# Strassen's seven block products in the feed-forward down product of a transformer kernel

## The chip, the cores and the metric

The kernel runs on one core of one Trainium2 chip. The metric is the device time of one execution in microseconds (us); the median over runs counts.

## What is computed

The reference applies two layers of one block family and two of another to x [256 tokens, 1024]. Eight times in it stands a gated feed-forward with an inner width of 2816, in single precision:

```python
def swiglu_ffn(h, w_gate, w_up, w_down):
    return (jax.nn.silu(h @ w_gate) * (h @ w_up)) @ w_down
...
        x = x + 0.5 * swiglu_ffn(rms_norm(x, ffn1_norm[l]), ffn1_w_gate[l], ffn1_w_up[l], ffn1_w_down[l])
```

Between them stand mixers (convolution, pooling, attention; a gated token mixer; a recurrence) that the change leaves alone. The change concerns the last product of each feed-forward: A [256 tokens, 2816] by w_down [2816, 1024].

## The kernel before

**Three products.** Every large product is made of two-part numbers: an operand is split into a high part (fp32r, a rounded copy) and a low part (the rest), and high by high, high by low and low by high are added up in PSUM (`three_products`, L187). Weights arrive in units of 128 x 1024. A unit goes through a ring of six places: SyncE loads `raw` once `w_lo` of the unit six before it is made (L778), ScalarE copies it to `w_hi` (L790, or L175 outside the loops), VectorE subtracts to `w_lo` (L799, L182), TensorE uses both and raises `unit_used`.

**One feed-forward stage** (`ffn_stage`, L737) runs over 22 inner tiles t of 128. For each tile `pe_step` (L969) makes the gate product and the up product from one unit each (`hidden`, L946: eight matmuls of 512 columns at L939, eight of 256 at L943) and then `add_down` (L961) for the tile before: four quarters (two token tiles by two halves of 512 output columns), three matmuls each, L188 to L190, added up in banks 0 to 3 through the whole stage. Banks 4 to 7 hold the gate and up products of even and odd tiles.

In between, for each tile: ScalarE copies half of the gate bank (L810), VectorE adds the other (`add_gate`, L884), GpSimd multiplies by the row scale (L851), ScalarE makes silu (L815), GpSimd multiplies again (L856), ScalarE and VectorE add up the up product (L820, L890), VectorE multiplies the two (`make_gated`, L897) and splits the result into `g_hi` (L902) and `g_lo` (L904). Each engine works through its own list in the order written (`act_step`, `dve_step`, `pool_step`); nothing is reordered at run time.

At the end of the stage the last tile's down product gives the four quarters one after the other (L1016), and a `Join` (L296) adds them to x, transposes x on TensorE (`turn`, L378) and makes the two parts of the next stage's input. A layer's join can also multiply by a row before adding (`square_y`, `gain_y`).

Of the kernel before, what the change touches and what calls it, by code (L numbers as in the profile page):

```python
# [6 lines left out]
F32 = mybir.dt.float32  # L7
# [5 lines left out]
P = 128  # L13
# [5 lines left out]
FT = DFF // P  # L19
UNIT = 1024  # L20
RING = 6
AHEAD = 4
BEFORE = 2
HALF = 512
# [51 lines left out]
class Core:  # L76
# [4 lines left out]
    def __init__(self, nc, ctx, dram):  # L81
# [18 lines left out]
        self.g_hi = sb("g_hi", [P, 2, S], F32R)  # L100
        self.g_lo = sb("g_lo", [P, 2, S], F32R)
# [15 lines left out]
        self.up_sum, self.gated = pair(2, 0), pair(2, 1)  # L117
# [8 lines left out]
        self.first_unit = 0  # L126
        self.units = dram["w"].shape[0]
# [23 lines left out]

    def next_gain(self):

        place = self.work[:, 18 + self.gain_loads % 2, :]
        self.gain_loads += 1
        return place, self.gain_loads

    def load_unit(self, sp, n):
        if n >= self.units:
            return  # L160
        if n >= RING:
            sp.wait_ge(self.lo_ready, n - RING + 1)
        sp.dma_start(self.raw[:, n % RING, :], self.dram["w"][n, :, :]).then_inc(self.landed[n % RING], 16)
# [23 lines left out]
def three_products(nc, out, stat_hi, stat_lo, mov_hi, mov_lo, first, last):  # L187
    nc.tensor.matmul(out, stat_hi, mov_hi, start=first, stop=False)  # L188
    nc.tensor.matmul(out, stat_hi, mov_lo, start=False, stop=False)  # L189
    return nc.tensor.matmul(out, stat_lo, mov_hi, start=False, stop=last)  # L190


def unit_there(c, pe, n):
    pe.wait_ge(c.lo_ready, n + 1)
# [53 lines left out]
def banks(c):  # L248
    return lambda t, h: c.bank[2 * t + h][:, :]

# [45 lines left out]
class Join:  # L296
# [12 lines left out]
    def __init__(self, c, gain_col, by=None, sources=None, row=None, post=None, start=False, spread=True,  # L309
# [37 lines left out]
        self.turned = 0  # L347

# [132 lines left out]
    def first_half_scalar(self, act):  # L481

        if self.squared:
            return
        self.square(act)
        self.square(act)
# [6 lines left out]
    def scalar(self, act):  # L493
# [27 lines left out]
        if self.post is not None:  # L521
# [4 lines left out]
            c.split_hi(act, self.first_unit + AHEAD)  # L526
# [77 lines left out]

    def vector(self, dve):
# [6 lines left out]
        while self.row is not None and self.y_gained < 4:  # L612
            i = self.y_gained
            dve.wait_ge(s["y_squares"].sem, s["y_squares"].at(i + 1))
            if self.order[i][1] == 1:
                self.mean_y(dve, i)
            self.gain_y(dve)
            if self.waiting and self.order[i] == (0, 1):
                self.add_y(dve)
# [24 lines left out]
        else:  # L644
# [6 lines left out]
            for t in range(NT):  # L651
# [3 lines left out]
                c.split_lo(dve, self.first_unit + BEFORE + 1 + t)  # L655
# [81 lines left out]
def ffn_stage(c, join, out, aside=None):  # L737

    nc = c.nc
    count = 3 * FT
    late = join.post is not None
    first = join.take_units(count)
    down = [c.bank[i] for i in range(4)]
    gate = [c.bank[4], c.bank[5]]
    up = [c.bank[6], c.bank[7]]  # L750
    s = c.marks("ffn_", {"half_copied": 2 * FT, "gate_made": FT, "gate_scaled": FT, "silu_ready": FT,
                         "silu_scaled": FT, "product": 3 * FT, "gated_ready": FT})
    quad = out.s["quad"]
    out.quarters = [(quad.sem, quad.at(q + 1)) for q in range(3)] + [(c.unit_used, first + count)]
    LOOPS = (FT - 4) // 2
# [4 lines left out]
    def gate_unit(t):  # L760
        return 3 * t - 1 if t else 0

    def down_unit(f):

        return 3 * f + (6 if late and f == 0 else 4)

    def used_value(i, m):
        return first + m + 1 if i is None else i * RING + (first + m + 1)

    def value(name, i, k, per=1):  # L770
        return s[name].at(k) if i is None else i * 2 * per + s[name].at(k)

    def sync(sp):
        with sp.Fori(0, count // RING) as i:
            for j in range(RING):
                n = first + RING + j
                sp.wait_ge(c.lo_ready, i * RING + (n - RING + 1))
                sp.dma_start(c.raw[:, n % RING, :], c.dram["w"][bass.ds(i * RING + n, 1), :, :]  # L778
                             .rearrange("o p n -> p (o n)")).then_inc(c.landed[n % RING], 16)
        out.load(sp)  # L780

    def hi_units(act, i, ms):
        for m in ms:
            n = first + m
            if i is None:
                c.split_hi(act, n)
                continue
            act.wait_ge(c.landed[n % RING], i * 16 + 16 * (n // RING + 1))
            act.wait_ge(c.unit_used, i * RING + (n - RING + 1))
            nc.scalar.activation(c.w_hi[:, n % RING, :], c.raw[:, n % RING, :], ACT.Copy).then_inc(c.hi_ready, 1)  # L790

    def lo_units(dve, i, ms):
        for m in ms:
            n = first + m
            if i is None:
                c.split_lo(dve, n)
                continue
            dve.wait_ge(c.hi_ready, i * RING + n + 1)
            nc.vector.tensor_tensor(c.w_lo[:, n % RING, :], c.raw[:, n % RING, :],  # L799
                                    c.w_hi[:, n % RING, :].bitcast(F32), ALU.subtract).then_inc(c.lo_ready, 1)  # L800

    def new_units(t):

        if late and t < 2:
            return (5 + t,)
        return (3 * t + 1, 3 * t + 2, 3 * t + 3) if t else ()

    def gate_half(act, i, t):
        act.wait_ge(c.unit_used, used_value(i, gate_unit(t)))
        nc.scalar.activation(c.gate_sum[:, t % 2, :], gate[t % 2][:, S:2 * S],  # L810
                             ACT.Copy).then_inc(s["half_copied"].sem, 1)

    def make_silu(act, i, t):
        act.wait_ge(s["gate_scaled"].sem, value("gate_scaled", i, t + 1))
        nc.scalar.activation(c.silu[:, t % 2, :], c.gate_scaled[:, t % 2, :],  # L815
# [2540 lines left out]
```

## Time and profile before

| | |
|---|---|
| median of 3 runs | 2153.45 us (2152.34 to 2154.03) |
| profiled execution, first to last instruction | 2149.8 us |
| left around the profiled span, against the median | 3.65 us |
| TensorE (PE) busy | 2112.0 us, 98% |
| VectorE (DVE) | 1512.8 us, 70% |
| ScalarE (ACT) | 1144.4 us, 53% |
| GpSimd (POOL) | 366.7 us, 17% |
| chain that ended last | PE 86%, DVE 7%, ACT 4% |

The page has one time for the profiled execution, its span; the runs are timed from outside it, and the difference of 3.65 us is what lies around. PE is a matmul, PEld a weight load beside it. A "mean ns" of a matmul is its latency; matmuls overlap, so their rate is read from the starts of successive ones. When two instructions of one engine follow each other directly, the next begins slightly before the one before ends.

### The profile page before, as it was taken

How to read it: one execution, taken by the hardware profiler on the slowest of the kernel's cores; microseconds unless marked ns; L12 is line 12 of the kernel's file. 1: busy time of each engine (PE TensorE's matmuls, PEld its weight loads, DVE VectorE, ACT ScalarE, POOL GpSimd, SP SyncE). 2: the span in 40 equal slices, each digit the busy share in tenths (PEclk: the TensorE clock that was granted, in tenths of full speed). 3: DMA queues.
4: the chain of work that ended last, by engine and by line, in shares of the span. 5: the costliest groups of instructions: out<-in, count | busy, mean ns of one | idle time of the engine just before them, and what ended most of it. 6: DMA issues, size and time to landing. Idle time of an engine off the chain costs nothing.

```text
span 2149.8 us, 39015 instructions
## 1 busy us (share of the span) xinstructions
PE 2112.0 (98%) x13570; PEld 1799.7 (84%) x13570; DVE 1512.8 (70%) x2382; ACT 1144.4 (53%) x1951; POOL 366.7 (17%) x462
## 2 busy tenths in 40 slices
PE   8999999999999999999999999999999999999998
PEld 7888888888888788888888988888888777868887
DVE  6666976667667966667667767667766787677666
ACT  5455755446456755455455445546545454355445
POOL 1111211112111211112111002111111202301111
PEclk9999999999999999999999999999999999999999
DMA  6655435555555345546556554556565453036653
GB/s 253 197 183 184 147 120 201 197 190 172 198 182 193 119 146 194 197 167 197 197 182 226 187 185 162 181 196 205 208 197 183 152 176 103 14 109 203 197 181 128
DMA packets 104401, 376.70 MB, mean 175 GB/s; under 512 B 11764, under 2 KB 12276, under 8 KB 104180
## 3 DMA queue, kind: packets, MB, share of 16 engines
q1 hardware_dynamic: 104308, 375.42, 52.0%
q8 instruction: 63, 1.03, 0.2%
q14 instruction: 30, 0.25, 0.0%
HBM read 373.29 MB, written 1.05 MB: 174 GB/s over the span
## 4 chain that ended last, share of the span: by engine, by line
PE 86%; DVE 7%; ACT 4%; issue 1%; POOL 1%; DMA 1%; SPq 0%; DVEq 0%; POOLq 0%; ACTq 0%
PE bank L939 27%; PE bank L943 14%; PE bank L188 13%; PE bank L189 13%; PE bank L190 13%; DVE w_lo L182 2%; ACT act L478 1%; PE bank L1222 1%; ACT w_hi L175 1%; DVE act L588 1%; PE bank L2215 0%; PE bank L388 0%; PE bank L2205 0%; DVE x L573 0%; ACT work L440 0%
## 5 line engine op out<-in xcount | busy, mean ns | idle before, releaser
L939 PE MATMUL bank<-act,w_hi 128*128 128x512 f32 x2816 | 704.4, 392 | 4.1 <-DVE work L884 2.2
L939 PEld LDWEIGHTS bank<-act,w_hi 128*128 128x128 f32 x2816 | 514.7, 188 | 107.9 <-DVE act L588 4.2
L799 DVE TENSOR_TENSOR w_lo<-raw,w_hi 128x1024 fp32r<-128x1024 f32 x432 | 502.8, 1219 | 4.3 <-issue 1.0
L790 ACT ACTIVATE w_hi<-raw 128x1024 fp32r<-128x1024 f32 x432 | 425.0, 1050 | 2.3
L943 PEld LDWEIGHTS bank<-act,w_lo 128*128 128x128 f32 x2816 | 384.1, 190 | 27.7
L943 PE MATMUL bank<-act,w_lo 128*128 128x256 f32 x2816 | 392.5, 282 | 0.0
L890 DVE TENSOR_TENSOR work<-bank,work 128x256 f32<-128x256 f32 x176 | 74.6, 424 | 376.8 <-ACT work L820 376.8
L182 DVE TENSOR_TENSOR w_lo<-raw,w_hi 128x1024 fp32r<-128x1024 f32 x248 | 294.6, 1219 | 57.3 <-ACT w_hi L175 57.2
L851 POOL TENSOR_TENSOR work<-work,rb 128x256 f32<-128x256 f32 x176 | 129.6, 737 | 1037.9 <-DVE work L884 1037.9
L188 PE MATMUL bank<-w_hi,g_hi 128*128 128x512 f32 x704 | 277.0, 394 | 0.9
L189 PE MATMUL bank<-w_lo,g_hi 128*128 128x512 f32 x704 | 275.9, 392 | 0.0
L190 PE MATMUL bank<-w_hi,g_lo 128*128 128x512 f32 x704 | 274.0, 389 | 0.0
L175 ACT ACTIVATE w_hi<-raw 128x1024 fp32r<-128x1024 f32 x248 | 250.8, 1051 | 43.2 <-PE bank L190 36.5
L810 ACT ACTIVATE work<-bank 128x256 f32<-128x256 f32 x176 | 67.3, 382 | 307.7 <-PE bank L943 307.2
L815 ACT ACTIVATE work<-work 128x256 f32<-128x256 f32 x176 | 73.4, 417 | 282.9 <-POOL work L851 282.7
L188 PE MATMUL bank<-w_hi,act 128*128 128x512 f32 x496 | 198.1, 399 | 2.5 <-DVE act L2738 1.4
L190 PE MATMUL bank<-w_hi,act 128*128 128x512 f32 x496 | 193.4, 390 | 0.0
L189 PE MATMUL bank<-w_lo,act 128*128 128x512 f32 x496 | 193.2, 390 | 0.0
L190 PEld LDWEIGHTS bank<-w_hi,g_lo 128*128 128x128 f32 x704 | 132.2, 188 | 28.9
L188 PEld LDWEIGHTS bank<-w_hi,g_hi 128*128 128x128 f32 x704 | 132.8, 189 | 25.1 <-DVE w_lo L182 2.1
L189 PEld LDWEIGHTS bank<-w_lo,g_hi 128*128 128x128 f32 x704 | 132.9, 189 | 21.1
L856 POOL TENSOR_TENSOR work<-work,rb 128x256 f32<-128x256 f32 x176 | 129.9, 738 | 91.5 <-ACT work L815 91.5
(286 smaller groups left out, 2206.3 us busy)
## 6 DMA issues: line engine op xcount, KB each, us to landing
raw<-w_dram SPq DMA_DIRECT2D x680, 512.0 KB, 4.4
work<-rows_dram SPq DMA_DIRECT2D x13, 512.0 KB, 6.1
work<-rrows_dram SPq DMA_DIRECT2D x5, 512.0 KB, 4.0
x<-x_dram SPq DMA_DIRECT2D x2, 512.0 KB, 3.8
out<-x SPq DMA_DIRECT2D x4, 256.0 KB, 2.0
work<-work SPq DMA_DIRECT2D x2, 504.0 KB
work<-g_dram SPq DMA_DIRECT2D x1, 640.0 KB, 9.7
work<-dist_dram SPq DMA_DIRECT2D x2, 256.0 KB, 4.9
```

What stands on the lines that cost most here:

```text
L175: self.nc.scalar.activation(self.w_hi[:, n % RING, :], self.raw[:, n % RING, :], ACT.Copy).then_inc(self.hi_ready, 1)
L182: self.nc.vector.tensor_tensor(self.w_lo[:, n % RING, :], self.raw[:, n % RING, :], self.w_hi[:, n % RING, :].bitcast(F32), ALU.subtract). ...
L188: nc.tensor.matmul(out, stat_hi, mov_hi, start=first, stop=False)
L189: nc.tensor.matmul(out, stat_hi, mov_lo, start=False, stop=False)
L190: return nc.tensor.matmul(out, stat_lo, mov_hi, start=False, stop=last)
L790: nc.scalar.activation(c.w_hi[:, n % RING, :], c.raw[:, n % RING, :], ACT.Copy).then_inc(c.hi_ready, 1)
L799: nc.vector.tensor_tensor(c.w_lo[:, n % RING, :], c.raw[:, n % RING, :], c.w_hi[:, n % RING, :].bitcast(F32), ALU.subtract).then_inc(c.lo_ ...
L851: nc.gpsimd.tensor_tensor(c.gate_scaled[:, t % 2, :], c.gate_sum[:, t % 2, :], c.rb[:, :], ALU.mult).then_inc(s["gate_scaled"].sem, 1)
L856: nc.gpsimd.tensor_tensor(c.silu_scaled[:, t % 2, :], c.silu[:, t % 2, :], c.rb[:, :], ALU.mult).then_inc(s["silu_scaled"].sem, 1)
L890: nc.vector.tensor_tensor(c.up_sum[:, p, :], up[p][:, 0:S], c.up_sum[:, p, :], ALU.add).then_inc(s["product"].sem, 1)
L939: nc.tensor.matmul(bank[:, :], c.w_hi[:, slot(m), k * P:(k + 1) * P], c.act[:, k, :, :], start=k == 0, stop=False)
L943: return nc.tensor.matmul(bank[:, 0:S], c.w_lo[:, slot(m), k * P:(k + 1) * P], c.act_hi[:, k, :], start=False, stop=k == KT - 1)
```

## The change

The 22 inner tiles are taken in eleven pairs ("duos"). A duo's down product has 2 x 2 blocks of A (token tile by inner tile) and 2 x 2 blocks of w_down (inner tile by output half): eight block products before, seven after, by Strassen's scheme with shared sums. Six products of each duo go to their own banks P1, P3 to P7 in the loop. The seventh, A12 by the right half of the odd tile's weights, waits: its parts of A are kept for all eleven duos, and at the end of the stage five units ("rights") are loaded once more and multiplied into P1.

Sums of weights (four of 128 x 512 per duo) and sums of A's blocks (four of 128 x 128) are made by GpSimd. A third weight operand per duo is split like a unit. The gate and up products share banks 4 and 6. At the end three quarters come from VectorE sums of the banks while TensorE works on the deferred product, and the fourth is bank 1. A stage has 71 units instead of 66.

```diff
-        self.g_hi = sb("g_hi", [P, 2, S], F32R)
-        self.g_lo = sb("g_lo", [P, 2, S], F32R)
+        self.late_parts = sb("late_parts", [P, 8 * P], F32R)
...
-    count = 3 * FT
+    last = DUOS - 1
+    count = 6 * DUOS + DUOS // 2
...
+    def act_parts(act, i, p):
+        hi_right_part(act, i, p)
+        hi_late(act, i, p)
+        hi_right(act, i, p)
+        hi_third(act, i, p, used(right_unit(p - 1)) if p else None)
+
+    def act_step(act, i, p):
+        t = 2 * p
+        gate_half(act, i, t, gate_bank(t))
+        hi_unit(act, i, gate_unit(t + 2))
         make_silu(act, i, t)
+        up_half(act, i, t, up_bank(t))
+        hi_unit(act, i, gate_unit(t + 2) + 1)
+        hi_early(act, i, p)
+        gate_half(act, i, t + 1, gate_bank(t + 1))
+        hi_unit(act, i, gate_unit(t + 3))
+        make_silu(act, i, t + 1)
+        up_half(act, i, t + 1, up_bank(t + 1))
+        hi_unit(act, i, gate_unit(t + 3) + 1)
+        hi_left(act, i, p)
...
+    def sums_of_left(pool, i, p):
...
+        nc.gpsimd.tensor_tensor(T1, right(m, c.raw), left(m, c.raw), ALU.subtract).then_inc(s["pooled"].sem, 1)
...
+        nc.gpsimd.tensor_tensor(right(m, c.raw), left(n, c.raw), right(m, c.raw),
+                                ALU.subtract).then_inc(s["pooled"].sem, 1)
+
+    def second_sum(pool, i, p):
+        nc.gpsimd.tensor_tensor(T2, left(right_unit(p), c.raw), T1, ALU.subtract).then_inc(s["pooled"].sem, 1)
+
+    def right_sum(pool, i, p):
...
+        nc.gpsimd.tensor_tensor(right(n, c.raw), T2, right(n, c.raw), ALU.subtract).then_inc(s["pooled"].sem, 1)
+
+    def difference(pool, i, p):
...
+        nc.gpsimd.tensor_tensor(S3, A11, A21, ALU.subtract).then_inc(s["pooled"].sem, 1)
+
+    def late_sums(pool, i, p):
+        pool.wait_ge(s["gated"].sem, value("gated", i, 2 * p + 2, 2))
+        nc.gpsimd.tensor_tensor(S1, A21, A22, ALU.add).then_inc(s["pooled"].sem, 1)
...
+        nc.gpsimd.tensor_tensor(S2, S1, A11, ALU.subtract).then_inc(s["pooled"].sem, 1)
...
+        nc.gpsimd.tensor_tensor(S4, A12, S2, ALU.subtract).then_inc(s["pooled"].sem, 1)
...
+    def pool_step(pool, i, p):
+        t = 2 * p
         scale_gate(pool, i, t)
         scale_silu(pool, i, t)
+        difference(pool, i, p)
+        if p:
+            sums_of_left(pool, i, p)
...
+        scale_gate(pool, i, t + 1)
+        if 0 < p < last:
+            second_sum(pool, i, p)
+        scale_silu(pool, i, t + 1)
+        if 0 < p < last:
+            right_sum(pool, i, p)
+        if p < last:
+            late_sums(pool, i, p)
+
+    def lend_lo(pool, q):
...
+        nc.gpsimd.tensor_tensor(c.w_lo[:, n % RING, :], c.raw[:, n % RING, :], c.w_hi[:, n % RING, :].bitcast(F32),
+                                ALU.subtract).then_inc(s["pooled"].sem, 1)
...
+    def dve_parts(dve, i, p):
+        lo_right_part(dve, i, p)
+        lo_late(dve, i, p)
+        lo_unit(dve, i, right_unit(p))
+        lo_third(dve, i, p)
+
+    def dve_step(dve, i, p):
+        t = 2 * p
         add_gate(dve, i, t)
+        lo_unit(dve, i, gate_unit(t + 2))
         add_up(dve, i, t)
         make_gated(dve, i, t)
+        lo_unit(dve, i, gate_unit(t + 2) + 1)
+        lo_early(dve, i, p)
+        add_gate(dve, i, t + 1)
+        lo_unit(dve, i, gate_unit(t + 3))
+        add_up(dve, i, t + 1)
+        make_gated(dve, i, t + 1)
+        lo_unit(dve, i, gate_unit(t + 3) + 1)
+        lo_unit(dve, i, left_unit(p))
...
+    def pe_step(pe, i, p):
+        for e in range(2):
+            t = 2 * p + e
+            pe.wait_ge(s["gate_made"].sem, value("gate_made", i, t, 2))
+            hidden(pe, i, gate_unit(t), gate_bank(t))
+            pe.wait_ge(s["up_made"].sem, value("up_made", i, t, 2))
+            hidden(pe, i, gate_unit(t) + 1, up_bank(t))
+            if e == 0:
+                left_products(pe, i, p - 1)
+            else:
+                right_products(pe, i, p - 1)
```

`left_products` makes P1 and P7 (six matmuls of 512 columns), `right_products` P6, P5, P4 and P3 (twelve); the deferred product at the end is 33 matmuls. `hi_late` and `lo_late` split the 128 x 512 of S1, S2, S4 and A22 after the sum S4; `hi_right` waits for `right_sum`, `hi_third` for `second_sum`, `hi_left` for the second of `sums_of_left`. In the first duo all four weight sums stand at the head of GpSimd's list, ahead of the wait for the rows. In the last duo VectorE makes S1, S2 and S4, `hi_left`, `hi_right` and two splits of reloaded units stand ahead of the odd tile's steps, and GpSimd makes the low parts of two reloaded units (`lend_lo`).

## Rows read from the trace of the kernel before

**Rows 1.** The page: busy time of TensorE, its clock and the traffic in 40 slices.
```profile
PE 2112.0 (98%) x13570; PEld 1799.7 (84%) x13570; DVE 1512.8 (70%) x2382; ACT 1144.4 (53%) x1951; POOL 366.7 (17%) x462
...
PEclk9999999999999999999999999999999999999999
...
GB/s 253 197 183 184 147 120 201 197 190 172 198 182 193 119 146 194 197 167 197 197 182 226 187 185 162 181 196 205 208 197 183 152 176 103 14 109 203 197 181 128
```

**Rows 2.** Waits of TensorE: us in total, times, longest; the largest of a feed-forward.
```profile
PE bank L939 <- DVE work L884: 2.2, 2, 1.1
```

**Rows 3.** Timeline of TensorE, one inner tile: start us, us, what.
```profile
82.14 0.40 PE L188 MATMUL bank<-w_hi,g_hi 128*128 128x512 f32 x1
...
84.89 1.98 PE L939 MATMUL bank<-act,w_hi 128*128 128x512 f32 x8
...
87.66 2.00 PE L939 MATMUL bank<-act,w_hi 128*128 128x512 f32 x8
...
90.45 0.40 PE L188 MATMUL bank<-w_hi,g_hi 128*128 128x512 f32 x1
```

**Rows 4.** Groups of VectorE by shape: count | busy us, mean ns | idle before.
```profile
L799 DVE TENSOR_TENSOR w_lo<-raw,w_hi 128x1024 fp32r<-128x1024 f32 x432 | 502.8, 1219 | 4.3 <-issue 1.0 <-ACT w_hi L790 0.6
...
L897 DVE TENSOR_TENSOR work<-work 128x256 f32<-128x256 f32 x176 | 74.9, 426 | 16.7 <-POOL work L856 8.6 <-DVE work L890 0.5
...
L884 DVE TENSOR_TENSOR work<-bank,work 128x256 f32<-128x256 f32 x176 | 74.3, 422 | 42.6 <-ACT work L810 42.4
...
L2996 DVE TENSOR_TENSOR act<-work,act 128x512 fp32r<-128x512 f32 x8 | 5.2, 684 | 0.0
```

**Rows 5.** The same for ScalarE and GpSimd.
```profile
L790 ACT ACTIVATE w_hi<-raw 128x1024 fp32r<-128x1024 f32 x432 | 425.0, 1050 | 2.3
...
L815 ACT ACTIVATE work<-work 128x256 f32<-128x256 f32 x176 | 73.4, 417 | 282.9 <-POOL work L851 282.7
...
L820 ACT ACTIVATE work<-bank 128x256 f32<-128x256 f32 x176 | 66.9, 380 | 91.1 <-PE bank L943 91.1
...
L2948 ACT ACTIVATE act<-work 128x512 fp32r<-128x512 f32 x8 | 4.6, 615 | 0.0
...
L851 POOL TENSOR_TENSOR work<-work,rb 128x256 f32<-128x256 f32 x176 | 129.6, 737 | 1037.9 <-DVE work L884 1037.9
```

**Rows 6.** GpSimd's L2344, all and the two from 1866: ns min/median/max; timelines.
```profile
L2344 POOL TENSOR_TENSOR work<-work,const x20: 1263/1274/2307, 1805.2 to 1874.5; 128x512 f32<-128x512 f32 x20
...
L2344 POOL TENSOR_TENSOR work<-work,const x2: 1303/1776/2248, 1866.7 to 1868.0; 128x512 f32<-128x512 f32 x2
...
1866.68 3.52 POOL L2344 TENSOR_TENSOR work<-work,const 128x512 f32<-128x512 f32 x2 [1.30 <-PE bank L2198]
...
1866.96 2.11 DVE L2600 TENSOR_TENSOR work<-work 128x1024 f32<-128x1024 f32 x1
```

**Rows 7.** Timelines of VectorE and GpSimd in a join, from 494 us.
```profile
494.39 1.22 DVE L182 TENSOR_TENSOR w_lo<-raw,w_hi 128x1024 fp32r<-128x1024 f32 x1
...
494.56 1.46 POOL L549 TENSOR_TENSOR small<-small,const 128x1 f32<-128x1 f32 x1 [5.81 <-DVE small L654]
...
496.24 0.55 POOL L549 TENSOR_TENSOR small<-small,const 128x1 f32<-128x1 f32 x1
```

**Rows 8.** Timelines of both engines, where VectorE has one input in PSUM.
```profile
1805.06 1.29 DVE L2355 TENSOR_TENSOR work<-bank,work 128x512 f32<-128x512 f32 x2 [1.25 <-PE bank L2173]
...
1805.24 2.97 POOL L2344 TENSOR_TENSOR work<-work,const 128x512 f32<-128x512 f32 x2 [30.33 <-ACT work L2292]
```

**Rows 9.** Timeline of TensorE at both ends of the second feed-forward stage.
```profile
299.87 2.14 PE L939 MATMUL bank<-act,w_hi 128*128 128x512 f32 x8 [0.30 <-DVE act L588]
...
483.88 0.39 PE L190 MATMUL bank<-w_hi,g_lo 128*128 128x512 f32 x1
...
485.95 2.13 PE L939 MATMUL bank<-act,w_hi 128*128 128x512 f32 x8 [0.23 <-DVE act L588]
```

**Rows 10.** Timelines of GpSimd and VectorE at the head of that stage.
```profile
301.51 1.17 POOL L554 TENSOR_TENSOR small<-small,const 128x1 f32<-128x1 f32 x2 [14.45 <-DVE small L558]
...
304.61 2.36 DVE L182 TENSOR_TENSOR w_lo<-raw,w_hi 128x1024 fp32r<-128x1024 f32 x2 [0.46 <-ACT w_hi L175]
...
307.50 0.73 POOL L851 TENSOR_TENSOR work<-work,rb 128x256 f32<-128x256 f32 x1 [4.82 <-DVE work L884]
```

More of the change, by code:

```diff
@@ L802, in new_units @@
[L802 to L811, printed above, removed]
-    def make_silu(act, i, t):
-        act.wait_ge(s["gate_scaled"].sem, value("gate_scaled", i, t + 1))
-        nc.scalar.activation(c.silu[:, t % 2, :], c.gate_scaled[:, t % 2, :],
-                             ACT.Silu).then_inc(s["silu_ready"].sem, 1)
@@ L849, in scale_gate @@
+        nc.scalar.activation(U1, P1[:, :], ACT.Copy).then_inc(s["high"].sem, 1)
+        hi_unit(act, None, RIGHTS[4])
+        if out.early:
+            out.square(act)
+            out.square(act)
+        else:
+            for _ in range(3):
+                out.square_y(act)
+        act.wait_ge(c.unit_used, first + used(RIGHTS[0]))
+        c.split_hi(act, first + count)
+        c.split_hi(act, first + count + 1)
     def scale_gate(pool, i, t):
[L850 removed]
+        pool.wait_ge(s["gate_made"].sem, value("gate_made", i, t + 1, 2))
@@ new lines, in vector @@
+        lo_unit(dve, None, RIGHTS[4])
+        second_of(dve)
+        third_of(dve)
+        quarter_00(dve)
+        if out.early:
+            fourth_of(dve)
+            out.add_y(dve)
+            quarter_10(dve)
+            out.add_y(dve)
+            quarter_01(dve)
+            out.add_y(dve)
+        else:
+            fourth_of(dve)
+            quarter_01(dve)
+            quarter_10(dve)
+            for _ in range(3):
+                out.take_y(dve)
+        c.split_lo(dve, first + count)
@@ new lines, in tensor @@
+        left_products(pe, None, last)
+        right_products(pe, None, last)
+        first_there(pe)
+        lo_there(pe, None, last, RIGHT)
+        deferred(pe, last, last_hi, last_lo)
+        for n, q in enumerate((1, 0, 2, 3, 4)):
+            m = RIGHTS[q]
+            if q in (0, 3):
+                pe.wait_ge(s["pooled"].sem, s["pooled"].at(LENT + (q == 0)))
+            else:
+                low_there(pe, None, m)
+            deferred(pe, 2 * q, left(m, c.w_hi), left(m, c.w_lo))
+            deferred(pe, 2 * q + 1, right(m, c.w_hi), right(m, c.w_lo), n == 4).then_inc(c.unit_used, 1)
+            if out.early and n == 3:
@@ L1021, in tensor @@
                 out.turn(pe)
-        last.then_inc(c.unit_used, 1)
+                out.turn(pe)
+        if out.early:
+            out.turn(pe)
     return Stage(sync, scalar, vector, gpsimd, tensor)
```

624 lines of the change are left out of this document (436 added, 188 removed).

## The prediction

> **What bounds the kernel now.** I read the page first: TensorE is busy 98% of the span, at a granted clock of nine or more tenths in every slice (the upper of its two levels, 2.4 GHz), and nothing else is above 70% [rows 1]. TensorE's waits inside feed-forward stages come next; the largest group is 2.2 us in all [rows 2]. So these stages run at the pace of matmuls, and the timeline of one tile gives the prices: from gate to up product 87.66 - 84.89 = 2.77 us; from the first down matmul to the next tile's 90.45 - 82.14 = 8.31 us; the down product's twelve matmuls 84.89 - 82.14 = 2.75 us, 0.229 each [rows 3]. A pair of tiles takes 16.6 us. There are 8 stages of 22 tiles (176 instructions of L897 [rows 4]). The second stage goes from 299.87 to 483.88 + 0.23 = 484.11, which is 184.2 us [rows 9].
>
> **What TensorE saves.** Seven block products for eight are three matmuls fewer per pair: 3 x 11 x 8 = 264, at 0.229 us 60.5 us, or 7.6 per stage. In the loop a pair costs it 4 x 2.78 + 18 x 0.229 = 15.24 us; the 33 deferred matmuls, 7.6 us, come at the end. That helps only while the others deliver a pair in less than 15.24, and break-even with the deferred work is near 15.9.
>
> **What the others get.** Per pair: VectorE makes seven splits of 128 x 1024 (six before), 1.22 us each, two products of 0.43, splits of 256, 512 and 128 columns (0.43, 0.68 and, on the line through these, 0.30), and four adds from PSUM of 0.42 [rows 4]: 12.5 us. ScalarE has seven high parts of 1.05, four copies of 0.38, two silus of 0.42, small parts of about 1.3 (0.62 for 512 columns) [rows 5]: 11.0 us. Both fit under 15.24. GpSimd has four scalings of 0.74 as before, and now four weight sums of 128 x 512, 1.27 unhindered [rows 6], and four sums of 128 x 128, 0.47 on the line through 0.74 and 1.27: 9.9 us. Shares alone would let this pass.
>
> **What decides: VectorE and GpSimd don't run side by side.** Before the change they hardly meet: GpSimd scales while VectorE waits for the up product. Elsewhere they meet. GpSimd's L2344 begins at 1866.68 and ends 1.303 later, at 1867.98. VectorE's 128 x 1024 op with two SBUF inputs begins at 1866.96, takes 2.11 instead of some 1.22, and ends at 1869.07: 1.09 after GpSimd's op. GpSimd's second L2344 takes 2.248 instead of 1.263 and ends at 1866.68 + 3.52 = 1870.20, 1.13 after VectorE's [rows 6]. In a join it is the very split that the loop is full of: L182 runs from 494.39 to 495.61, and a one-column GpSimd op started within it takes 1.46 instead of 0.55 [rows 7]. With one input in PSUM, VectorE isn't touched: two L2355 in 1.29 beside GpSimd [rows 8]. So each waits the other out, and the prices in turn are 1.09 for a split (0.13 hidden) and 1.13 for a weight sum (0.14 hidden).
>
> In turn, then, per pair: VectorE 7 x 1.09 + 2 x 0.30 + 0.30 + 0.55 + 0.15 = 9.2; GpSimd 4 x 0.60 + 4 x 1.13 + 4 x 0.33 = 8.2; together 17.5 us on something that they share, above 15.24 and above today's 16.6. This is the floor of a pair.
>
> The Trainium skill says more (SBUF — State Buffer, "Who interferes with whom"): a VectorE instruction with two SBUF inputs and a GpSimd one that reads SBUF take a shared port for the whole instruction, and the later one fully blocks. With whole durations the sum of a pair would be 10.8 + 9.9 = 20.7 us; the rows, with their hidden part, say 17.5. On the order that rule and rows agree.
>
> **The pair laid out.** The lists are in order, so I follow one pair from t = 0, when GpSimd ends S4 of the pair before. ScalarE: late part 0.65, right 1.62, third 2.57 (units back to back begin some 0.1 early). VectorE: third split ends 4.0, `add_gate` 4.4, next split 5.5. GpSimd's scaling waits for that: 6.1. Silu 6.55, second scaling 7.3, gated 7.8, difference 8.3. The pending split 9.4, first weight sum 10.55, early split 10.85, second weight sum 12.0, split 13.1, odd scaling 13.7, silu 14.15, `second_sum` 15.0, scaling 15.8, `right_sum` 17.1 (it stands directly behind, so the product waits), gated 17.4, split 18.5, S1 18.85, left split 19.95, S2 20.3, right part 20.45, S4 20.8. The next pair begins: **20.8 us per pair**. I take this over the floor of 17.5, since dependences leave holes which the floor has none of. TensorE isn't on this path: it would wait some 5.5 us per pair, most of it ahead of the odd gate product, for `add_gate` of the even tile.
>
> **Head of a stage.** GpSimd's roots end at 302.68, and two splits begin at 304.61; before, the first scaling begins at 307.50 [rows 10]. Now four weight sums go first, the splits among them: `right_sum` ends at 309.75, the next split 310.85, the first scaling 311.45. By the same steps the first S4 ends at 322.3, 22.4 after the stage's start. **Middle:** nine periods, 187.2. **Tail**, from the tenth S4: even `add_gate` 4.4, its gated 7.3; weight sums, splits and `hi_right` all stand ahead of the odd gate copy, so `right_sum` 14.1, odd `add_gate` 16.9, silu 19.1, `add_up` behind a reloaded unit's split 21.7; `lend_lo` (128 x 1024 on GpSimd, by the line 2.3) holds from 21.4 to 23.8; gated 24.1, three sums 25.2, third and late split 27.0, twelve matmuls 29.7, 33 deferred 37.3. Say 37.5. A stage: 22.4 + 187.2 + 37.5 = 247.1, against 184.2: +62.9, times eight +503 us.
>
> **What else.** Three quarters are summed, and squared or added, under the deferred matmuls; the gap from the last matmul to the next stage's first is now 484.11 to 485.95, with the last transposes in it [rows 9]. I take 1 us off per stage, bounds 0 and 3: -8. Eight stages load five more units, 8% more bytes of a traffic of 183 to 197 GB/s in their slices, where the first slice has 253 [rows 1], and over a longer stage: nothing; uncovered, five loads would cost some 13 us per stage. A left unit is asked for at t = -0.9 and wanted at 9.4, so loads aren't late. Shared banks 4 and 6 cost nothing by themselves: `add_gate` has the up product and the left products, 4.1 us, as cover, and this cover is what the 20.8 overrun. Reordered units, renamed marks and the new places of quarters issue nothing in the loop.
>
> Sum: 2149.8 + 503 - 8 + 3.65 = **2648 us**. The profiled span stands 3.65 under the median, which I add.
>
> **Rivals.**
> 1. *Tight packing:* the two take turns without holes, between 17.5 and 20 us. At 17.5 a stage is 22.4 + 157.5 + 35 = 214.9, in all +245 - 8: 2391. For it: queues often have something pending. Against: silu and ScalarE's three parts leave both idle.
> 2. *No turns, but a chain:* the turns might belong to L2344's shapes. Then the same list gives 15.65 per pair (GpSimd's 9.9, silu, ScalarE's and VectorE's parts in series), stage 16 + 140.9 + 31 = 187.9, in all +29 - 8: 2175. Against: rows 7 show a plain split doing it.
> 3. *TensorE sets the pace:* no turns, and the wait of `add_gate` is covered. Place: G1 behind the left products; price 7.6 per stage gained; it decides as soon as the others' pair stays under 15.24 us. 2149.8 - 60.5 - 8 + 3.65 = 2085. For it: the shares of 70, 53 and 17% today [rows 1]. Against: it needs both excuses.
> 4. *The clock falls* in TensorE's waits, 10 us or more in a tail. Nothing here shows the lower level: the tenths are nine throughout [rows 1]. Bounds: nothing, or the tail's 45 matmuls at half rate, 10.3 per stage, +82: 2730. The Trainium skill (TensorE: Matmul & The Clock Gate, Part 1) says that an idle TensorE falls to 1.2 GHz; no row here shows it. In the loop the waits would absorb slower matmuls.
>
> **How the numbers follow.** Forecast (20 to 21.5 per pair) 0.62, packing 0.16, chain without turns 0.08, TensorE's pace 0.07, clock 0.07. The range from 2390 (floor) to 2740 (lower clock in the tails) holds the first two and most of the last. About 0.2%, 4 us, is what a measurement of this kernel can tell from no change. Faster comes from rival 3 alone, 0.07; the chain at 2175 is slower still, with 0.02 for its end near no change; slower 0.91.
>
> **What the profile after would show.** L884 to L884 of the same parity 20.8 us apart. Splits with a mean well above 1.22 and maxima near 2.3; weight sums well above 1.27. TensorE busy at some 80% with waits for `add_gate` at the odd gate product, 3 to 4 us each. The three-product matmuls down by 264. Tails with TensorE idle for 10 us ahead of the last twelve matmuls, then 33 without a gap. Wrong would be: splits at 1.22 throughout; a pair at 15.2 to 15.7; GpSimd's ops at 1.27 next to running splits.

## The result, and the profile after

The changed kernel takes **2674.97 us** (median of 4 runs, 2673.91 to 2678.39), the kernel before, run beside it, 2153.57 us (2152.34 to 2154.03). The ratio is 1.2424, with a 95% interval from 1.2406 to 1.2441. The profiled execution spans 2676.6 us, 526.8 more than the span before.

The page after: engines, TensorE's clock and the traffic in 40 slices, and the chain that ended last by engine.

```profile
PE 2230.3 (83%) x13306; PEld 1860.4 (70%) x13306; DVE 1926.7 (72%) x2486; ACT 1357.9 (51%) x2359; POOL 1398.1 (52%) x1158
...
PEclk9998999988988999888998999998989899999998
...
GB/s 213 154 148 141 158 126 149 157 141 152 154 149 148 158 125 150 150 148 145 153 151 170 197 173 142 154 151 143 204 151 149 143 144 144 12 121 162 151 140 122
...
POOL 40%; PE 23%; issue 17%; DVE 11%; ACT 8%; POOLq 1%; ACTq 0%; DMA 0%; DVEq 0%; SPq 0%
```

No engine is above 83% now. TensorE has its 264 instructions fewer (13306, against 13570 in [rows 1]), and yet the end is set by GpSimd's chain: an engine that is busy for 52% of the span holds 40% of the path. Traffic is lower than before although five more units are loaded per stage, and transfers hold 0% of the path: over the whole kernel loads set nothing. The clock, nine tenths throughout in [rows 1], now has eights.

Groups after, by shape (count | busy us, mean ns | idle before, and on what):

```profile
L1157 DVE TENSOR_TENSOR w_lo<-raw,w_hi 128x1024 fp32r<-128x1024 f32 x520 | 717.4, 1391 | 88.4 <-ACT w_hi L922 88.0
L1056 POOL TENSOR_TENSOR work<-work,rb 128x256 f32<-128x256 f32 x176 | 280.5, 1594 | 386.9 <-DVE work L1180 386.9
L1191 DVE TENSOR_TENSOR work<-work 128x256 f32<-128x256 f32 x176 | 167.3, 950 | 80.5 <-POOL work L1061 69.5
...
L1084 POOL TENSOR_TENSOR raw<-work,raw 128x512 f32<-128x512 f32 x88 | 125.1, 1422 | 1.3
...
L1092 POOL TENSOR_TENSOR work<-work 128x128 f32<-128x128 f32 x80 | 108.1, 1351 | 30.0 <-DVE work L1191 30.0
```

These answer to [rows 4, 5]. The split of weights went from 1219 to 1391 ns in the mean. The first scaling, 737 ns before, is 1594. The gated product, 426 before, is 950. The first of the three block sums at a pair's end takes GpSimd 1351 ns, and with nothing beside it such a sum takes 0.46 us (below). The operations that stood in the kernel before have no more data now; what is longer is waiting inside the instruction, as the next rows show.

Timelines after, first GpSimd's and then VectorE's, one pair of inner tiles (start us, us, what):

```profile
81.19 1.64 POOL L1056 TENSOR_TENSOR work<-work,rb 128x256 f32<-128x256 f32 x1 [4.50 <-DVE work L1180]
...
84.63 1.44 POOL L1088 TENSOR_TENSOR work<-work 128x128 f32<-128x128 f32 x1 [0.54 <-DVE work L1191]
...
87.41 1.36 POOL L1073 TENSOR_TENSOR raw<-raw 128x512 f32<-128x512 f32 x1
...
92.36 1.30 POOL L1084 TENSOR_TENSOR raw<-work,raw 128x512 f32<-128x512 f32 x1
...
96.87 0.46 POOL L1096 TENSOR_TENSOR work<-work 128x128 f32<-128x128 f32 x1
101.83 1.64 POOL L1056 TENSOR_TENSOR work<-work,rb 128x256 f32<-128x256 f32 x1 [4.50 <-DVE work L1180]
...
81.03 1.21 DVE L1157 TENSOR_TENSOR w_lo<-raw,w_hi 128x1024 fp32r<-128x1024 f32 x1
...
84.53 1.23 DVE L1157 TENSOR_TENSOR w_lo<-raw,w_hi 128x1024 fp32r<-128x1024 f32 x1
...
87.54 0.41 DVE L1180 TENSOR_TENSOR work<-bank,work 128x256 f32<-128x256 f32 x1
...
92.44 1.50 DVE L1191 TENSOR_TENSOR work<-work 128x256 f32<-128x256 f32 x1 [0.81 <-POOL work L1061]
```

The period of a pair is 101.83 - 81.19 = **20.64 us**. Read the meetings: the split of 81.03 ends at 82.24, and the scaling that began at 81.19 ends 0.59 later, at 82.83. The split of 84.53 ends at 85.76; the 128 x 128 sum begun within it ends at 86.07, 0.31 later. The other way round, GpSimd's L1084 ends at 93.66 and the gated product, begun 0.08 after it, at 93.94. The later one always ends its own work after the earlier one's end. Where nothing runs beside it, the same sum takes 0.46 (at 96.87). `add_gate`, with one input in PSUM, takes 0.41 at 87.54 beside the weight sum of 87.41, as [rows 8] had it.

Busy time of the engines in one pair, after (the stretch is that period):

```profile
81.19:101.83 20.64, 17.09 (x82) 14.45 (x82) 14.72 (x17) 9.91 (x16) 14.48 (x13) 0.92 0.45 152
...
80.00:90.00 10.00, 8.75 (x39) 7.60 (x40) 7.51 (x9) 3.82 (x7) 7.66 (x6) 0.83 0.47 157
90.00:100.00 10.00, 8.34 (x45) 6.85 (x43) 6.57 (x7) 5.45 (x9) 6.81 (x7) 1.00 0.46 155
```

The columns are PE, PEld, DVE, ACT and POOL, then the granted clock. GpSimd is busy for 14.48 us where its operations alone make 9.9, VectorE for 14.72 where they make 12.5: so some 6.8 us of a pair are the two engines waiting each other out, inside instructions that the page counts as busy.

TensorE's waits after (us in total, times, longest), to set beside [rows 2]:

```profile
PE bank L1318 <- DVE work L1180: 288.5, 88, 5.7
PE bank L197 <- DVE late_parts L1170: 85.4, 8, 12.0
...
PE bank L197 <- DVE act L3222: 4.0, 2, 2.1
```

One wait per pair, 3.3 us in the mean, for `add_gate`; and one per stage, 10.7 us, ahead of the last right product. The third line matters in the last experiments.

Both ends of the second stage after (timelines of TensorE, GpSimd and VectorE):

```profile
364.98 1.44 PE L1318 MATMUL bank<-act,w_hi 128*128 128x512 f32 x5 [0.30 <-DVE act L605]
...
572.65 0.46 POOL L1096 TENSOR_TENSOR work<-work 128x128 f32<-128x128 f32 x1
...
594.15 2.34 POOL L1128 TENSOR_TENSOR w_lo<-raw,w_hi 128x1024 fp32r<-128x1024 f32 x1 [1.44 <-ACT w_hi L922]
...
594.56 2.23 DVE L1191 TENSOR_TENSOR work<-work 128x256 f32<-128x256 f32 x1
...
599.60 0.76 PE L197 MATMUL bank<-w_hi,late_parts 128*128 128x512 f32 x1 [10.69 <-DVE late_parts L1170]
...
604.73 0.40 PE L197 MATMUL bank<-third,act 128*128 128x512 f32 x1
...
614.54 1.67 PE L1318 MATMUL bank<-act,w_hi 128*128 128x512 f32 x6
```

From the start to the tenth S4 are 573.11 - 364.98 = 208.1 us; the last deferred matmul ends at 613.11, so the tail is 40.0 and the stage **248.1 us**, against 184.2 in [rows 9]. The first twelve matmuls after the wait start 0.43 apart (599.60 to 604.73), nearly twice the 0.229 of [rows 3]. In the other tails 7 to 12 of the twelve are that slow: they take 4.35 to 5.26 us, 4.95 in the mean, where 2.75 is full speed. The windows of that time and of a later one say why:

```profile
595.00:600.00 5.00, 0.40 (x1) 0.43 (x2) 4.59 (x7) 2.54 (x6) 2.05 (x2) 0.50 0.61 210
...
605.00:610.00 5.00, 5.00 (x24) 4.14 (x23) 4.47 (x8) 3.05 (x6) 0.00 (x0) 1.00 0.54 200
...
1475.90:1480.90 5.00, 5.00 (x24) 4.29 (x23) 3.68 (x10) 4.17 (x13) 1.35 (x3) 0.75 0.26 93
```

TensorE stood still for 10.7 us, the granted clock was 0.50, the lower level of 1.2 GHz, and from 605 on it was back at 2.4. The third line is taken up later: full work in the join behind the fifth stage, at 0.75.

### The profile page after: what moved, and what is told of

Read it like the earlier page. It is cut to its first block, busy times and chain, and to the rows that moved or that the text cites. A ratio compares the mean times of both kernels' runs of the same rounds, so it can differ in the third digit from the quotient of the medians.

```text
span 2676.6 us, 40255 instructions
## 1 busy us (share of the span) xinstructions
PE 2230.3 (83%) x13306; PEld 1860.4 (70%) x13306; DVE 1926.7 (72%) x2486; ACT 1357.9 (51%) x2359; POOL 1398.1 (52%) x1158
## 4 chain that ended last, share of the span: by engine, by line
POOL 40%; PE 23%; issue 17%; DVE 11%; ACT 8%; POOLq 1%; ACTq 0%; DMA 0%; DVEq 0%; SPq 0%
POOL work L1056 10%; PE bank L197 5%; PE bank L198 5%; PE bank L199 5%; POOL work L1061 5%; POOL work L1070 4%; ACT w_hi L922 4%; POOL raw L1073 4%; POOL raw L1084 4%; POOL work L1092 4%; POOL work L1094 4%; POOL work L1077 3%; DVE w_lo L1157 2%; ACT work L966 1%; POOL work L1096 1%
## 5 line engine op out<-in xcount | busy, mean ns | idle before, releaser
L1318 PE MATMUL bank<-act,w_hi 128*128 128x512 f32 x2816 | 813.0, 436 | 289.6 <-DVE work L1180 288.5
L1157 DVE TENSOR_TENSOR w_lo<-raw,w_hi 128x1024 fp32r<-128x1024 f32 x520 | 717.4, 1391 | 88.4 <-ACT w_hi L922 88.0
L1056 POOL TENSOR_TENSOR work<-work,rb 128x256 f32<-128x256 f32 x176 | 280.5, 1594 | 386.9 <-DVE work L1180 386.9
L197 PE MATMUL bank<-w_hi,act 128*128 128x512 f32 x752 | 303.3, 403 | 34.4 <-DVE w_lo L1157 28.1
L198 PE MATMUL bank<-w_lo,act 128*128 128x512 f32 x752 | 295.7, 393 | 0.0
L199 PE MATMUL bank<-w_hi,act 128*128 128x512 f32 x752 | 295.2, 393 | 0.0
L191 DVE TENSOR_TENSOR w_lo<-raw,w_hi 128x1024 fp32r<-128x1024 f32 x184 | 229.6, 1273 | 57.3 <-ACT w_hi L184 57.2
L1191 DVE TENSOR_TENSOR work<-work 128x256 f32<-128x256 f32 x176 | 167.3, 950 | 80.5 <-POOL work L1061 69.5
L197 PEld LDWEIGHTS bank<-w_hi,act 128*128 128x128 f32 x752 | 142.3, 189 | 68.5 <-issue 25.2
L199 PEld LDWEIGHTS bank<-w_hi,act 128*128 128x128 f32 x752 | 142.3, 189 | 31.0
L1061 POOL TENSOR_TENSOR work<-work,rb 128x256 f32<-128x256 f32 x176 | 134.2, 762 | 53.5 <-ACT work L966 53.5
L198 PEld LDWEIGHTS bank<-w_lo,act 128*128 128x128 f32 x752 | 142.6, 190 | 26.1 <-issue 0.7
L197 PE MATMUL bank<-w_hi,late_parts 128*128 128x512 f32 x176 | 72.8, 414 | 85.4 <-DVE late_parts L1170 85.4
L1088 POOL TENSOR_TENSOR work<-work 128x128 f32<-128x128 f32 x88 | 117.0, 1329 | 46.3 <-DVE work L1191 46.3
```

The source lines that it names most:

```text
L191: self.nc.vector.tensor_tensor(self.w_lo[:, n % RING, :], self.raw[:, n % RING, :], self.w_hi[:, n % RING, :].bitcast(F32), ALU.subtract). ...
L1056: nc.gpsimd.tensor_tensor(c.gate_scaled[:, t % 2, :], c.gate_sum[:, t % 2, :], c.rb[:, :], ALU.mult).then_inc(s["gate_scaled"].sem, 1)
L1061: nc.gpsimd.tensor_tensor(c.silu_scaled[:, t % 2, :], c.silu[:, t % 2, :], c.rb[:, :], ALU.mult).then_inc(s["silu_scaled"].sem, 1)
L1191: nc.vector.tensor_tensor(pairs_of[t % 2], c.silu_scaled[:, t % 2, :], c.up_sum[:, t % 2, :], ALU.mult).then_inc(s["gated"].sem, 1)
L1318: nc.tensor.matmul(bank[:, :], c.w_hi[:, slot(m), k * P:(k + 1) * P], c.act[:, k, :, :], start=k == 0, stop=False)
```

## The experiments

The theory is the prediction's: VectorE and GpSimd take turns where both read SBUF, and the sums on GpSimd make a chain of such turns. The rivals are that the sums' mere length on GpSimd's list does it; that too much work was added whichever engine has it; and, for what the stage's end adds, the lent part of GpSimd or the lower clock.

### Does length or reading cost?

Two twins. In the pairs 1 to 9 of each stage the four weight sums gave way to operations of about their length at the same places: a memset, which reads nothing, and a subtraction of constants.

```diff
+    def clear(slot):
+        place = c.work[:, slot:slot + 2, :].rearrange("p a n -> p (a n)")
+        nc.gpsimd.memset(place[:, 0:1350], 0.0).then_inc(s["pooled"].sem, 1)
```

> In duos 1 to 9 of each stage the four weight sums on GpSimd are memsets of 1350 columns, some 1.27 us each: GpSimd's list is as long as before, but these four no longer read SBUF. The weight sums of those duos are left out of what is computed. Taking turns: VectorE's splits no longer wait for them; by the hand schedule a pair comes down from 20.6 to some 17.8 us (the scalings and block sums still meet splits), in all about 2470 us (2430 to 2530). If GpSimd's length alone made the chain, nothing changes: 20.6 us a pair and 2675 us.

> The twin of the memset kernel: at the same four places stand 128 x 512 subtractions of two constants in SBUF into free slots, 1.27 us unhindered. The weight sums of duos 1 to 9 are left out of what is computed. Taking turns: reading is what counts, so this one stays at some 20.6 us a pair and 2675 us (2620 to 2700), 150 to 250 us above its twin. If length alone counts: the same as its twin, within 20 us.

Memsets: 2542.83 us, ratio 1.1813 (1.1789 to 1.1836). Subtractions of constants: 2673.94, ratio 1.2422 (1.2397 to 1.2447). Groups by shape of the two kernels, memsets first:

```profile
L1182 DVE TENSOR_TENSOR w_lo<-raw,w_hi 128x1024 fp32r<-128x1024 f32 x520 | 666.4, 1294 | 120.0 <-ACT w_hi L922 119.9
...
L1108 POOL MEMSET work<- 128x1350 f32 x288 | 348.8, 1227 | 0.0
```

```profile
L1182 DVE TENSOR_TENSOR w_lo<-raw,w_hi 128x1024 fp32r<-128x1024 f32 x520 | 715.5, 1387 | 89.7 <-ACT w_hi L922 88.8
...
L1107 POOL TENSOR_TENSOR work<-const 128x512 f32<-128x512 f32 x288 | 382.4, 1338 | 0.0
```

The twins differ by 131 us, and the reading twin equals the changed kernel. The memset keeps its length beside running splits (1227 ns in the mean, none above 1243), so GpSimd's being occupied isn't what costs; its reading is. The saving was forecast at some 205 us and is 132, which puts 2542.83 just outside the 2430 to 2530 that were expected: a pair went to 18.7 us (the second scaling of the even tile from 79.40 to 98.12), not 17.8. Block sums and scalings still meet splits, as was expected, and the splits' mean is still 1294 ns; which step of that hand schedule was too short wasn't looked at.

### Does it cost without the change?

```diff
+        for n in range(2 if i is not None else 0):
+            nc.gpsimd.tensor_tensor(c.work[:, 3, n * HALF:(n + 1) * HALF], c.const[:, 0:HALF], c.const[:, HALF:2 * HALF],
+                                    ALU.subtract)
```

These lines stand behind the second scaling of each tile, in the kernel before. Nobody waits for them.

> The kernel before, with two more GpSimd subtractions of 128 x 512 constants behind the second scaling of each tile in the loops; nobody waits for their results. Taking turns: the gated product, its splits and the unit splits of VectorE wait for them, a tile comes to some 9.5 to 9.9 us instead of 8.31, in all 2300 to 2400 us, the mean of the splits well above 1.22 us. No turns: GpSimd has ample room (17% busy), 2154 us and splits at 1.22.

2294.3 us, ratio 1.0658 (1.0637 to 1.068). By shape:

```profile
L799 DVE TENSOR_TENSOR w_lo<-raw,w_hi 128x1024 fp32r<-128x1024 f32 x432 | 502.8, 1219 | 4.3 <-issue 1.6
...
L900 DVE TENSOR_TENSOR work<-work 128x256 f32<-128x256 f32 x176 | 215.2, 1223 | 39.8 <-POOL work L856 36.3
L905 DVE CAST g_hi<-work 128x256 fp32r<-128x256 f32 x176 | 187.6, 1066 | 12.3
...
L851 POOL TENSOR_TENSOR work<-work,rb 128x256 f32<-128x256 f32 x176 | 129.8, 738 | 794.5 <-DVE work L887 794.5
```

Work for which no one waits, on an engine that is idle for 83% of the span, makes this kernel 6.6% slower. That GpSimd's own list became too long isn't the reason: ahead of the first scaling of a tile it still stands idle for VectorE, 794.5 us in all (last line). The time is just under the 2300 to 2400 that were expected. The place was a miss: I expected the splits to be longer, and they are untouched at 1219. The two subtractions run beside the gated product and the conversion behind it and end before the next splits, so the gated product goes from 426 to 1223 ns and the conversion from 303 to 1066.

### Which sums, and what if VectorE has them?

In three kernels the sums themselves are kept, and are put into VectorE's list: all eight of a pair, the four block sums alone, the four weight sums alone. The edit for all of them, cut (the other two have half of it):

```diff
         lo_unit(dve, i, gate_unit(t + 2))
+        if p:
+            first_sum(dve, i, p)
         add_up(dve, i, t)
         make_gated(dve, i, t)
+        difference(dve, i, p)
         lo_unit(dve, i, gate_unit(t + 2) + 1)
+        if p:
+            left_sum(dve, i, p)
...
         lo_unit(dve, i, gate_unit(t + 3))
+        if p:
+            second_sum(dve, i, p)
+            right_sum(dve, i, p)
         add_up(dve, i, t + 1)
         make_gated(dve, i, t + 1)
+        late_sums(dve, i, p)
```

> All eight sums of a duo are made by VectorE; GpSimd keeps the four scalings and the two lent low parts. Taking turns: VectorE has some 15.0 us of work per pair by the starts of successive ops, plus waits for four scalings and for ScalarE, so 16 to 17.5 us a pair, in all about 2355 us (2250 to 2450): far better than 2675, not below 2153. Rival, that GpSimd's long list was the whole matter: the pair falls to TensorE's 15.24 us, in all 2085 to 2160.

> Only the four sums of A's blocks (128 x 128) move from GpSimd to VectorE, in all duos; the weight sums stay on GpSimd. On GpSimd they take 1.44, 1.38, 1.32 and 0.46 us for 0.47, each waiting for a split; on VectorE 0.29 each. Taking turns: the chain loses some 2.2 of 20.6 us a pair, in all about 2500 us (2450 to 2560). By unhindered durations (0.47 against 0.29) the move would save 0.7 us a pair, 2620 us.

> Only the four weight sums move from GpSimd to VectorE; the block sums stay on GpSimd. Taking turns: VectorE is as full as with all sums on it (17.25 us a pair there) and waits with the chain for the blocked block sums, some 18.7 us a pair, about 2520 us (2450 to 2580), some 100 us above the kernel with all eight on VectorE.

| sums on VectorE | us | ratio (interval) | pair, us |
|---|---|---|---|
| none (the change) | 2674.97 | 1.2424 (1.2406 to 1.2441) | 20.64 |
| four block sums | 2579.42 | 1.1976 (1.1954 to 1.1998) | 19.6 |
| four weight sums | 2515.31 | 1.1678 (1.1657 to 1.1699) | 18.74 |
| all eight | 2403.91 | 1.1165 (1.1146 to 1.1184) | 17.25 |

Timelines of GpSimd, block sums moved and then weight sums moved, give two of the periods (96.71 - 77.14 = 19.6 and 113.24 - 94.50 = 18.74):

```profile
77.14 1.64 POOL L1058 TENSOR_TENSOR work<-work,rb 128x256 f32<-128x256 f32 x1 [7.02 <-DVE work L1188]
...
96.71 1.65 POOL L1058 TENSOR_TENSOR work<-work,rb 128x256 f32<-128x256 f32 x1 [7.02 <-DVE work L1188]
```

```profile
94.50 1.65 POOL L1058 TENSOR_TENSOR work<-work,rb 128x256 f32<-128x256 f32 x1 [4.50 <-DVE work L1181]
...
113.24 1.64 POOL L1058 TENSOR_TENSOR work<-work,rb 128x256 f32<-128x256 f32 x1 [4.50 <-DVE work L1181]
```

The first row of each kernel shows that the scaling still waits out one split. The savings of the halves are 96 and 160, together 255, and of all 271: nearly additive, 80 to 90 us of time for 1 us of period (10 periods and a head or tail in each of 8 stages). All eight sums and the weight sums alone came out in the expected ranges; the block sums missed, with 2579 against 2450 to 2560. Moving them took 1.1 us off a pair and not the 2.2 that they had waited: the splits which they had waited for are still in VectorE's list, and GpSimd now stands idle 7.02 us ahead of the even scaling, where it was 4.50. With all eight moved one pair looks so (the windows of that kernel, columns as above):

```profile
78.83:96.08 17.25, 15.68 (x84) 13.19 (x83) 16.64 (x25) 9.93 (x16) 4.77 (x4) 1.00 0.54 182
```

VectorE is busy for 16.64 of 17.25 us. Of the turns some 1.8 us are left on GpSimd's side (4.77 us for four scalings of 0.74), and the sums' own time has come in place of the others; 17.25 is still above the 16.6 of the pair before. So no division of these sums between the two engines that was tried brings the change under the kernel before, though for two different reasons. A mixture in which only some pairs are in Strassen's form wasn't tried, nor were sums on ScalarE, which is busy for 9.93 us of that pair.

### Is TensorE's saving real?

```diff
-                last = down_quarter(f, m, t, h, begin)
+                if (t, h) != (0, 1) or f % 2 == 0:
+                    last = down_quarter(f, m, t, h, begin)
```

> The kernel before without the second quarter of the down product of every odd inner tile but the last: 3 x 10 x 8 = 240 matmuls of 512 columns left out of what is computed, and no sums added. If TensorE sets the pace before and such a matmul costs 0.229 us, 55 us less: 2099 us. If something else is close behind TensorE, less is gained.

This kernel leaves out one block product in every second inner tile and computes nothing in its place. 2100.06 us, ratio 0.9751 (0.9736 to 0.9766): 54.5 us for 240 matmuls, 0.227 each. Three matmuls fewer are worth what the prediction said as long as nothing else is added.

### The end of a stage

The tail took 40.0 us for 37.5. Two things in its timeline could be taken away: GpSimd's lent low part, which begins at 594.15 and beside which the last gated product takes 2.23 for 0.42; and the lower clock after the wait. First the lent part is held back, until the last gated product, or until VectorE's late part:

```diff
         pool_step(pool, None, last)
+        pool.wait_ge(s["gated"].sem, s["gated"].at(FT))
         lend_lo(pool, 3)
```

```diff
         pool_step(pool, None, last)
+        lo_there(pool, None, last, LATE)
         lend_lo(pool, 3)
```

> One wait more: GpSimd begins the first lent low part (128 x 1024, 2.34 us) only once the last gated product is made. In the changed kernel it began 0.41 us before that product, which took 2.23 us for 0.43. Taking turns: the product is freed, the tail of each stage is 1.8 us shorter, eight stages 14 us: some 2660 us against 2675. No turns: no gain, 2675 or a little above for the later low part.

> After the run in which the lent low part only moved its wait from the gated product (0.42 us then) to the sum S2 (2.31 us for 0.29): GpSimd now begins it behind the low part of the late blocks, so no two-input VectorE op ahead of the last twelve matmuls waits for it. Taking turns: some 2 us less in each tail, 16 us in all, 2659 us against 2675. If the lent part costs nothing there: 2675.

2678.94 us, ratio 1.2435 (1.2418 to 1.2452), and 2677.17, ratio 1.2428 (1.2411 to 1.2445): no gain, both are misses. The first one's timelines of GpSimd and VectorE:

```profile
596.30 2.44 POOL L1128 TENSOR_TENSOR w_lo<-raw,w_hi 128x1024 fp32r<-128x1024 f32 x1 [2.34 <-DVE work L1192]
...
596.58 2.31 DVE L1102 TENSOR_TENSOR work<-work 128x128 f32<-128x128 f32 x1
```

The gated product has its 0.42 again, and the block sum two instructions on takes 2.31: the meeting was moved, not removed. In the second kernel the meeting ahead of the last product is gone. The last right product starts 595.18 - 587.22 = 7.96 us after the odd scaling, where after the change it was 599.60 - 589.84 = 9.76: 1.8 earlier, in every tail, and yet nothing at the end. Its waits tell where part of it went:

```profile
PE bank L197 <- DVE late_parts L1171: 70.9, 8, 10.2
...
PE bank L405 <- DVE x L590: 12.0, 10, 3.7
PE bank L197 <- DVE act L3223: 11.6, 2, 6.7
```

Ahead of the last product 14.5 us of waiting are gone; but TensorE waits 11.6 us for L3223, against 4.0 for the same place after the change, and 12.0 for the transposes' input, against 7.9. From the start of one feed-forward stage to the start of the next, the first four stretches became shorter by 6.8 us together, the fifth by 0.2, and the last three became longer by 6.1, the last one counted to the kernel's end. There the joins wait for other things.

Then the clock. TensorE was given products of constants to do in its wait, 28 or 22, into a bank that is free:

```diff
         left_products(pe, None, last)
+        pe.wait_ge(s["gate_made"].sem, s["gate_made"].at(FT))
+        keep_busy(c, pe, 22, gate_bank(FT - 1))
         right_products(pe, None, last)
```

> 28 matmuls of 256 columns of constants into the free gate bank, behind the last gate sum, in TensorE's 12 us wait of each tail. If the clock's lower level makes the 45 matmuls behind the wait last 13.6 us instead of 10.3, they come back to 10.3 and eight stages save about 25 us: 2650 us. If the clock is without effect: 2675 us, or above where the constants' matmuls overrun the wait.

> 22 matmuls of constants instead of 28, in the same place. With 28 (each two passes in the trace) they ran 2.0 us past the end of the wait, and the 45 matmuls behind ran at the upper clock, which cancelled. With 22 they should end with the wait: the clock's share of the tail, some 2 us per stage, comes off, 16 us in all, 2659 us. If the clock is without effect: 2675.

2678.38 us, ratio 1.2436 (1.2419 to 1.2453), and 2674.0, ratio 1.2417 (1.2401 to 1.2434). Both are misses. With 28 the products overran the wait (timeline of TensorE): they end at 601.91, where the last product could have begun some 2 us earlier.

```profile
589.56 12.35 PE L238 MATMUL bank<-const 128*128 128x256 f32 x56 [0.76 <-DVE work L1180]
601.56 0.58 PE L197 MATMUL bank<-w_hi,late_parts 128*128 128x512 f32 x1
```

With 22 they fit in five of the tails and hold up the last product by some 1.3 us in three; the twelve matmuls run at 0.23, and the transposes among the second stage's deferred products begin 606.75 - 588.01 = 18.7 us after the odd scaling, not 610.86 - 589.84 = 21.0. The clock did cost what its rows said, 12 x (0.43 - 0.23) = 2.4 us in this tail and 2.1 in the mean of the eight (the twelve take 2.88 us now, 4.95 after the change). But again the whole kernel isn't shorter: counted from start to start as above, the first four stretches gained 4.9 us together and the last four lost 4.0. Timelines of ScalarE and TensorE in that kernel, in the join after the sixth stage:

```profile
1864.46 0.63 ACT L3220 ACTIVATE act<-work 128x512 fp32r<-128x512 f32 x1 [1.01 <-DMA work<-pt_dram]
...
1868.79 0.79 PE L197 MATMUL bank<-w_hi,act 128*128 128x512 f32 x1 [4.90 <-DVE act L3224]
```

and the same place after the change:

```profile
1873.21 0.50 PE L197 MATMUL bank<-w_hi,act 128*128 128x512 f32 x1 [1.85 <-DVE act L3222]
```

ScalarE waits for the transfer of `pt_dram`, VectorE makes the low part behind it, and TensorE waits 4.90 us instead of 1.85. In that stretch the tail's gain met a transfer that had been hidden under the longer tail. What holds up the other late stretches wasn't followed to its source.

Last, the sums on VectorE, the lent part held back and 14 such products were put together:

> All eight sums on VectorE, the lent part behind the late split, and 14 matmuls of constants in the tail's wait: the three changes together. 2404 - 16 - 16 = 2372 us (2360 to 2390) if the tail's costs are as in the changed kernel. Still well above 2153, since a pair takes 17.25 us for VectorE.

2401.17 us, ratio 1.1143 (1.1128 to 1.1158). It was expected at 2360 to 2390, 32 us under the kernel with the sums on VectorE alone, 2403.91; the intervals of the two ratios overlap, so no gain is shown, a miss as well. No version in Strassen's form that was run is faster, and it is 247 us slower than the kernel before, run beside it. Its waits for the late low part ahead of the last product fell from 75.2 to 12.4 us, and the same join has a wait of 5.95 us on the low part behind `pt_dram`.

## Why the prediction was right

- **The turns** (floor, order and mechanism): as forecast. The twins and the reads added to the kernel before show it directly; the rival of a mere chain (15.65 us per pair, 2175) falls with them, and so does tight packing, at a period of 20.64.
- **The pair laid out**: 20.8 forecast, 20.64 measured. It isn't luck: counted from the end of the S4 before, at 76.70, the first weight sum ends at 10.63 (forecast 10.55), the second at 12.07 (12.0), the odd scaling at 13.75 (13.7), `right_sum` at 16.96 (17.1) and the odd gated product at 17.24 (17.4). One meeting went the other way round, with the split ahead of the difference (84.53 and 84.63), at no cost. The rule in the Trainium skill (SBUF — State Buffer, "Who interferes with whom") gave an estimate of 20.7 from whole durations. The trace agrees on who blocks whom. That the estimate is so near is chance: about 0.15 us of the later instruction lies under the earlier one, as the rows of before had it, and the period is near 20.7 because of holes between turns and not because whole durations add up.
- **Head**: 22.4 forecast, 22.5 measured in the second stage (S4 of the first pair ends at 387.44, the stage begins at 364.98), and so in four others. In the first, third and fifth stage it is 24.3, 26.7 and 26.8. In the third, GpSimd has work of the join ahead of the weight sums, and its first one (626.57 in the row below) begins 12.0 us after the stage's start at 614.54; the prediction had read the second stage alone. **Middle**: 187.2 forecast; 208.1 - 22.5 = 185.6, and within 0.1 of that in all eight.

```profile
626.57 1.26 POOL L1070 TENSOR_TENSOR work<-raw 128x512 f32<-128x512 f32 x1
```

- **Tail**: 37.5 forecast, 40.0 measured in this stage, 39.5 in the mean of the eight. The step that was too small is the one that let the last right product's twelve matmuls go at 0.229: here they went at 0.43. The wait before them ended at 26.5 us from the tenth S4, forecast 27.0. The 33 deferred matmuls took 8.4 us for 7.6, because the eight transposes of 610.86 stand among them.
- **The clock**: it was kept as a rival of its own that lowers everything in the tail, 45 matmuls and +82 us. What came is in between. It fell in every tail, but only 7 to 12 of the 45 matmuls ran before it was back. It also fell in the loop, where a window at 0.83 stands beside one at 1.00, once per pair, behind the wait of 3.3 us; there TensorE isn't on the path and this costs nothing. The prediction had said that waits would absorb it, and they did: TensorE is busy for 17.09 us of a pair where 15.24 were forecast, and idle for 3.55 where 5.5 were. The Trainium skill (TensorE: Matmul & The Clock Gate, Part 1) says that an idle TensorE falls to 1.2 GHz. No row of before could show it, and the trace after agrees: 0.50 was granted from 595 to 600, in the idle 10.7 us.
- **Joins**: 1 us less per stage was forecast. It is 0.4 in the one read (614.54 - 613.11 = 1.43, against 1.84), and what lies outside the stages did not shrink by 8 us but grew by 10.0: of the growth of the span, 526.8, the eight stages have 516.8. Behind the first four stages the stretches are each 0.2 to 0.4 us shorter, behind the last four 2.6 to 3.3 longer. Three of those four have TensorE busy at the lower clock, as in the third window above at 0.75; this costs at most 4.8 us in the three together. They have waits too: 3.29 us in the row below, where the kernel before waits 1.01, and 1.85 at 1873.21, where it has none. What made the stretch behind the seventh stage 2.6 us longer stays open.

```profile
1475.50 2.82 PE L405 MATMUL bank<-const,x 128*128 128x128 f32 x12 [3.29 <-DVE x L590]
```

- **TensorE's saving**: 0.229 each was right (0.227), and it is on no path: the odd gate product waits for `add_gate` longer than the matmuls saved.

The sum stood at 2648 and the time is 2675. Over all eight stages the tails make 16 us of the difference, the three long heads 11, and what lies outside the stages 18. The shorter middles gave back 12; 1 comes off because the eight stages of before are together that much longer than eight times the second one; and the profiled span, 3.65 under the median before, is 1.6 above it now, which takes 5 off. Together that is the 27 us: the total is nearer than its parts, some of which cancel.

## What to carry to other kernels

Before work is moved to an idle engine, ask what the busy one does at that moment and whether both read SBUF: here 7 us of new work per pair on GpSimd made the pair 4 us longer, and even work that no one waits for cost 6.6%. Lay out one period by hand on the lists as they stand, with turns where two such instructions meet: the engines' own sums (12.5, 11.0 and 9.9 us, under TensorE's 15.24) let it pass, the layout gave 20.8 for 20.64. And an algorithm that saves on the bounding engine must be judged by the period of the others, since the saving is worth nothing beyond the point at which the next chain is as long.

## What had not been expected

- The granted clock is lower for parts of the loop too (0.83 and then 1.00 in the two windows of 10 us), where TensorE's waits are 3.3 us, and not only in the 10.7 us of a tail.
- A conversion of 128 x 256 with a single input waits for GpSimd like the operations with two (1066 ns for 0.30); a memset of GpSimd meets nothing (1227 ns beside splits).
- Tails that were made up to 2.3 us shorter gave nothing in all: the joins that followed had waits of their own, a transfer's among them, that only appeared when the tail no longer covered them (followed to their source in one place alone).
- A product of constants of 256 columns stands in the trace as two matmuls of 0.22 us each, so 28 of them filled 12.35 us and not half of it.
